# Loading the last 81 weight slabs four at a time instead of two

**Trace summary.** One profiled execution on the slowest core, in us unless ns is written; L12 is line 12 of the kernel. 1 busy time (PEld: TensorE's weight loads), 2 busy tenths in 40 slices (PEclk: granted clock), 3 DMA queues, 4 the chain that ended last, 5 costly groups with the idle time before them and its releaser, 6 DMA issues.

```text
span 499.1 us, 6521 instructions; the slowest of 8 cores (494.1 to 499.1 us)
## 1 busy us (share of the span) xinstructions
PE 466.5 (93%) x2209; PEld 270.2 (54%) x2209; DVE 186.2 (37%) x214; ACT 182.3 (37%) x232; POOL 46.8 (9%) x65
## 2 busy tenths in 40 slices
PE   1979999999999999999999999999999999999663
PEld 1756656665566556556556556438888733333111
DVE  2757747656573833521441015281110011100101
ACT  4765187665767560150250032353232100012100
POOL 1620133222322120000000000000000000000000
PEclk9989999999999999999999999999999999999999
DMA  7979997796669769978779899999999999999993
GB/s 210 311 227 305 340 319 241 221 323 253 226 249 302 274 220 315 359 242 302 271 223 302 280 319 337 329 336 344 339 326 341 332 343 341 349 345 341 348 314 130
DMA packets 33448, 147.62 MB, mean 296 GB/s; under 512 B 3844, under 2 KB 4996, under 8 KB 25992
## 3 DMA queue, kind: packets, MB, share of 16 engines
q1 hardware_dynamic: 32408, 146.28, 87.3%
q10 hardware_dynamic: 1008, 0.92, 0.7%
HBM read 146.66 MB, written 0.52 MB: 295 GB/s over the span
## 4 chain that ended last, share of the span: by engine, by line
PE 84%; DMA 10%; SPq 3%; DVE 1%; issue 0%; ACT 0%; DVEq 0%; ACTq 0%
PE bank L664 33%; PE bank L654 12%; PE bank L655 11%; PE bank L656 11%; DMA stages<-w_slabs 10%; PE bank L677 3%; PE bank L690 3%; PE bank L678 3%; PE bank L679 3%; SPq L561 3%; PE bank L705 1%; PE bank L772 1%; PE bank L774 1%; PE bank L773 1%; PE bank L793 1%; PE bank L797 1%
## 5 line engine op out<-in xcount | busy, mean ns | idle before, releaser
L654 PE MATMUL bank<-act,w_hl 128*128 128x512 f32 x256 | 105.3, 411 | 14.5 <-DVE act L1013 10.9
L655 PE MATMUL bank<-act,w_hl 128*128 128x512 f32 x256 | 101.6, 397 | 0.0
L656 PE MATMUL bank<-act,w_hl 128*128 128x512 f32 x256 | 101.2, 395 | 0.0
L664 PE MATMUL bank<-stages,x_own 128*64 128x512 f32 x396 | 92.1, 600 | 0.0
L654 PEld LDWEIGHTS bank<-act,w_hl 128*128 128x128 f32 x256 | 49.0, 192 | 45.5 <-issue 36.0
L1006 DVE TENSOR_TENSOR w_hl<-stages,w_hl 128x1024 fp32r<-128x1024 f32 x37 | 46.1, 1253 | 61.7 <-ACT w_hl L836 61.4
L656 PEld LDWEIGHTS bank<-act,w_hl 128*128 128x128 f32 x256 | 49.1, 192 | 10.9
L655 PEld LDWEIGHTS bank<-act,w_hl 128*128 128x128 f32 x256 | 49.3, 192 | 9.6 <-issue 0.2
L836 ACT CAST w_hl<-stages 128x1024 fp32r<-128x1024 f32 x37 | 38.2, 1040 | 39.5 <-DMA stages<-w_slabs 17.0
L664 PEld LDWEIGHTS bank<-stages,x_own 128*64 128x64 f32 x396 | 25.7, 136 | 49.5 <-issue 49.5
L1082 DVE SCALAR_TENSOR_TENSOR xc<-xr_pad,cols,xc 128x512 f32<-128x512 f32 x32 | 27.3, 852 | 3.9 <-DVE xr_pad L1073 1.4
(11 more groups left out here) (205 smaller groups left out, 490.5 us busy)
## 6 DMA issues: line engine op xcount, KB each, us to landing
stages<-w_slabs SPq DMA_DIRECT2D x132, 512.0 KB, 7.1
stages<-w_pairs SPq DMA_DIRECT2D x21, 1024.0 KB, 24.3
late_stages<-w_pairs SPq DMA_DIRECT2D x11, 1024.0 KB, 21.0
lru_stages<-w_pairs SPq DMA_DIRECT2D x7, 1024.0 KB, 20.1
ring_stages<-w_pairs SPq DMA_DIRECT2D x6, 1024.0 KB, 24.2
lru_stages<-w_slabs SPq DMA_DIRECT2D x10, 512.0 KB, 6.7
stages<-xT SPq DMA_DIRECT2D x8, 512.0 KB, 12.2
late_stages<-w_slabs SPq DMA_DIRECT2D x8, 512.0 KB, 9.6
```

The source lines that it names most:

```text
L654: pe.matmul(dst, hi, act[:, k, 0, :], start=k == 0, stop=False)
L655: pe.matmul(dst, hi, act[:, k, 1, :], start=False, stop=False)
L656: mm = pe.matmul(dst, lo, act[:, k, 0, :], start=False, stop=k == KC - 1)
L664: mm = pe.matmul(dst[a * OWN:(a + 1) * OWN, :], own, slab[:, a * SEQ:(a + 1) * SEQ], start=k == 0, stop=last)
```

**Starting point.**

| what | value |
|---|---|
| time, median of 3 runs | 499.41 us (498.38 to 500.0) |
| the profiled execution's own time | 500.6 us |
| its span on the slowest core (core 5) | 499.1 us |
| spans of all cores | 494.1 to 499.1 us |
| PE busy | 466.5 us, 93% of the span |
| DVE, ACT busy | 186.2 us, 182.3 us |
| main queue q1 | 146.28 MB, 87.3% of the 16 engines' span |
| chain that ended last | PE 84%, DMA 10%, SyncE's issuing 3% |

**Reference program.**

```python
h = rms_norm(x, norm_g[l])
proj = jnp.einsum('bsd,de->bse', h, w_in[l])
q, k, v, g_attn, xr, g_lru, m_attn, m_lru = jnp.split(proj, split_points, axis=-1)
...
ua = jnp.einsum('bse,ed->bsd', ya, w_up_attn[l])
ub = jnp.einsum('bse,ed->bsd', yb, w_up_lru[l])
merged = jax.nn.sigmoid(m_attn) * ua + jax.nn.sigmoid(m_lru) * ub
x = x + jnp.einsum('bsd,de->bse', merged, w_out[l])
pg = jax.nn.sigmoid(jnp.einsum('bsd,de->bse', rms_norm(x, ple_norm_g[l]), w_ple_gate[l]) + b_ple_gate[l])
x = x + jnp.einsum('bsk,kd->bsd', p[l], w_ple[l]) * pg
```

**Change tried.** The loads behind the last v slab are now of 1, 2, 2, then nineteen times 4, then 2, 2, 1 and 1 slabs. A load of four takes four adjacent slots, and its source is laid out with 16 KB in one piece per partition. Three ring areas are joined, so that a row may go from one to the next. Of all rows of adjacent slots, the one whose youngest slab is oldest is taken; the rule is the same as before for loads of one and two. The bytes and the computation are the same.

```diff
+TAIL_LOADS = [1, 2, 2] + [4] * 19 + [2, 2, 1, 1]
...
-    last = NW - 2 - (NW - V_AT[KC - 2]) % 2
-    loads += [(("w", w), ("w", w + 1)) for w in range(V_AT[KC - 2], last, 2)] + [(("w", w),) for w in range(last, NW)]
+    loads.append((("w", V_AT[KC - 2]), ("w", V_AT[KC - 1])))
+    w = V_AT[KC - 1] + 1
+    for count in TAIL_LOADS:
+        loads.append(tuple(("w", w + c) for c in range(count)))
+        w += count
     return loads
...
+BESIDE = {("stage", STAGES - 1): ("tok", 0), ("lru", 2): ("own", 0), ("merged", 0): ("x1g", 0),
+          ("ring0", 1): ("ring1", 0), ("ring1", 1): ("ring2", 0)}
...
+def row_of(s, count):
+
+    row = [s]
+    while len(row) < count:
+        row.append(BESIDE.get(row[-1], (row[-1][0], row[-1][1] + 1)))
+    return row
...
-        if len(load) == 2:
-            at = min((s for s in age if BESIDE.get(s, (s[0], s[1] + 1)) in age),
-                     key=lambda s: max(age[s], age[BESIDE.get(s, (s[0], s[1] + 1))]))
-            taken = [at, BESIDE.get(at, (at[0], at[1] + 1))]
-        else:
-            taken = [min(age, key=lambda s: age[s])]
+        rows = [row_of(s, len(load)) for s in age]
+        taken = min((row for row in rows if all(s in age for s in row)), key=lambda row: max(age[s] for s in row))
...
-                    src = w_pairs[PAIRS.index(load)] if load in PAIRS else w_slabs[SINGLES.index(load)]
+                    src = {1: w_slabs, 2: w_pairs, 4: w_quads}[len(load)][{1: SINGLES, 2: PAIRS, 4: QUADS}[len(load)].index(load)]
                 sy.dma_start(slots_at(load[0], len(load)), src).then_inc(loaded[LOAD_SLOT[i]], 16)
```

More of the change, by code:

```diff
@@ L144 @@
 PAIRS = [load for load in LOADS if len(load) == 2 and SLABS[load[0][1]][0] != "rows"]
+QUADS = [load for load in LOADS if len(load) == 4]
 ROWS_PAIRS = [load for load in LOADS if len(load) == 2 and SLABS[load[0][1]][0] == "rows"]
@@ L209, in assign_slots @@
     return slot_of, before, last_in
-BESIDE = {("stage", STAGES - 1): ("tok", 0), ("lru", 2): ("own", 0), ("merged", 0): ("x1g", 0)}
 SLOT, BEFORE, LAST_ITEM = assign_slots()
@@ L326, with layer @@
 TAKE_BY_DVE = [g for g in range(len(GROUPS)) if g not in TAKE_BY_ACT]
-def layer(nc, w_slabs, w_pairs, x_rows, xT, x_own_in, pT_own, cols_in, bias_in, w_gates_in, valid_in, out):
+def layer(nc, w_slabs, w_pairs, w_quads, x_rows, xT, x_own_in, pT_own, cols_in, bias_in, w_gates_in, valid_in, out):
     ctx = ExitStack()
@@ L1209, in build_program @@
     layer(nc, dram("w_slabs", [len(SINGLES), P, SLAB]), dram("w_pairs", [len(PAIRS), P, 2 * SLAB]),
+          dram("w_quads", [len(QUADS), P, 4 * SLAB]),
           dram("x_rows", [XT_SLABS // 2, P, 2 * SLAB]),
@@ L1221, in lay_out_weights @@
     w_pairs = np.empty((len(PAIRS), P, 2, SLAB), np.float32)
-    places = [(w, slabs[i, :, a]) for slabs, loads in ((w_slabs, SINGLES), (w_pairs, PAIRS))
+    w_quads = np.empty((len(QUADS), P, 4, SLAB), np.float32)
+    places = [(w, slabs[i, :, a]) for slabs, loads in ((w_slabs, SINGLES), (w_pairs, PAIRS), (w_quads, QUADS))
               for i, load in enumerate(loads) for a, (_, w) in enumerate(load)]
@@ L1234, in lay_out_weights @@
         place[:] = rows[k * P:(k + 1) * P, col:col + SLAB]
-    return w_slabs.reshape(-1, P, SLAB), w_pairs.reshape(-1, P, 2 * SLAB)
+    return w_slabs.reshape(-1, P, SLAB), w_pairs.reshape(-1, P, 2 * SLAB), w_quads.reshape(-1, P, 4 * SLAB)
 def kernel(x, p, norm_g, w_in, q_norm_g, k_norm_g, conv_w, conv_b, lru_wr, lru_br, lru_wi, lru_bi, lru_lambda,
@@ L1240 @@
     f = lambda a: np.asarray(a, dtype=np.float32)
-    w_slabs, w_pairs = lay_out_weights(*(f(a)[0] for a in (w_in, w_up_attn, w_up_lru, w_out, w_ple_gate, w_ple)))
+    w_slabs, w_pairs, w_quads = lay_out_weights(*(f(a)[0] for a in (w_in, w_up_attn, w_up_lru, w_out, w_ple_gate, w_ple)))
     per_chunk = lambda v: f(v).reshape(-1, P).T
@@ L1264 @@
         own = xs[end - OWN:end].reshape(OWN, 2, 2, SEQ).transpose(2, 0, 1, 3).reshape(P, 2, SEQ)
-        in_maps.append({"w_slabs": w_slabs, "w_pairs": w_pairs, "x_rows": np.ascontiguousarray(x_rows),
+        in_maps.append({"w_slabs": w_slabs, "w_pairs": w_pairs, "w_quads": w_quads, "x_rows": np.ascontiguousarray(x_rows),
                         "xT": np.ascontiguousarray(xT), "x_own_in": np.ascontiguousarray(own),
```

**Outcome.** Run time went up by 2.2%.

| what | before | after |
|---|---|---|
| time, median | 499.52 us (4 runs) | 511.31 us (4 runs) |
| ratio, 95% interval | | 1.0221 [1.0175, 1.0267] |
| profiled execution's own time | 500.6 us | 508.87 us |
| its span, slowest core | 499.1 us (core 5) | 507.3 us (core 6) |
| spans of all cores | 494.1 to 499.1 us | 499.5 to 507.3 us |

The account below looks back on a forecast made before the run. The prediction took the weights' transfer to bound the kernel's end. Piece rate and work after the last landing counted 0, load issue 1.5 us: 499.4 + 1.5 = 500.9 us, range 497.0 to 506.0.

Parts of the forecast that it names:

- The bound: Kernel's end: transfer of the weights sets the time, DMA engines at share 1.00 and 343 GB/s, 1.53 us per slab.
- The rate of larger pieces: Tail loads: pieces of 16 KB move no faster than those of 8 KB; counted 0.
- The way to the other side: Tail's 81 slabs: larger pieces raise 343 to 350 GB/s, giving 2.5 us back, 496.9 us; faster by over 0.3%: 0.22.
- The work behind the last landing: Kernel's end: the last loads stay small, so matmuls after the last slab lands stay 1.09 us; counted 0.
- The issue of loads: While v slabs are used: a load of four waits for four adjacent free slots, eating the thin backlog; 1.5 us lost.
- a fifth of one step: Estimated loss from later loads while v slabs are used: 1.5 us, where slots come free 7.56 us apart.
- The slower side: Whole kernel: slower by over 0.3%, chance 0.45.
- A second load of four that waits: While v slabs are used: if a second quad waits too, the DMA engines run dry; no size of its own.

**Why the prediction was wrong.**

The main cause of the measured outcome: while TensorE works through the rows and v slabs, slots (the buffers of one slab each) come free only every 7.6 us, when it is done with v slabs 9, 11 and 13, and at 1.53 us a slab the queue of loads must be filled at least five slabs ahead of each such moment. The change puts fewer slabs into it (slab 193 instead of 198 ahead of v slab 9, 201 instead of 208 ahead of v slab 13), the DMA engines run dry, and since the transfers set the end, almost none of the idle time is made good: 9.8 us of transfer are missing between 360 and 410 us, of a loss of 2.2% [1.75%, 2.67%], about 11 us. In all eight kernels of this document the order by rate in that stretch, from 335 GB/s before down to 260, is the order by ratio, save for the three that lost least (317 to 317.5 GB/s, 0.27 to 0.52%), which can't be told apart by it.

- **The bound.** It was said that the kernel ends when the last slab has landed, at a rate of 343 GB/s. That held: from 410 to 480 us all cores move 337 to 345 GB/s in the kernel before, the changed one and the two made from the kernel before (its rings opened late; each two pairs waiting together).
- **The rate of larger pieces, counted as 0.** Held. Rates behind 410 us are equal, and with every load of four split into two transfers of 8 KB pieces, with the same waits, the ratio is 1.0241 [1.0189, 1.0293], against 1.0221 [1.0175, 1.0267] with the 16 KB pieces. "DMA: Bandwidth & Descriptors" (the Trainium skill, section "Measured") advises transfers of 1 MiB and more for at least 75% of the peak, from a measurement with one core loading and GpSimd issuing. This case doesn't contradict it: the pairs of 1 MiB ran at 343 GB/s and the loads of 2 MiB at no more. The way to the other side, 2.5 us from faster pieces, was priced over 81 slabs where the loads of four carry 76; nothing of it was seen.
- **The work behind the last landing, counted as 0.** Half right. In the slowest core's chain TensorE still ran 10.52 us behind the last load of four, and ended some 1.7 us later than the last landing alone would have had it. Those 1.7 us go with a lower clock (first sixteen matmuls 5.35 us, and 3.65 us in another core at a clock of 1.00), and core 2, at 507.2 us only 0.1 us shorter, had a clock of 1.00 there. And with pairs at the end instead of fours nothing was gained (1.0036 [1.0004, 1.0067] against 1.0027 [0.9991, 1.0062]), so it carries none of the result that could be measured.
- **The issue of loads, counted as "a fifth of one step, 1.5 us".** Here the prediction fails. The mechanism was named: a load of four waits for its last slot, and a second one may wait too, with issues in steps of 7.56 us against a backlog of 7.5 us at the least. The size was not worked out but guessed: 1.5 us, where some 11 us were lost. The landing rows say that the kernel before was already at the edge (7.5 us from issue to landing at the least, against steps of 7.56); then each slab that isn't issued ahead of a step costs 1.53 us in full, and nothing of "a fifth" is left. Held against the slots, the change is 5 slabs short ahead of v slab 9 and 7 ahead of v slab 13. The two aren't added: what stays dry in one stretch can't run dry again, and 7 slabs x 1.53 = 10.7 us is an estimate of the whole. The same estimate for each kernel that was run, against its ratio (the part above 1, times 499.5 us), has the order right and single sizes off by up to some 2 us:

  | kernel | most slabs short | estimate, us | measured, us |
  |---|---|---|---|
  | changed | 7 | 10.7 | 11.0 |
  | its slots and waits, each load of four as two pairs | 7 | 10.7 | 12.0 |
  | the same, each pair with its own wait | 5 | 7.7 | 9.4 |
  | before, rings opened late | 4 | 6.1 | 4.0 |
  | before, each two pairs with a joint wait | 2 | 3.1 | 2.6 |
  | fours only from slab 214 on | 1 | 1.5 | 1.3 |
  | the same, and pairs at the end | 1 | 1.5 | 1.8 |

- **Why the slabs are missing.** The prediction had the load of four wait for its own last slot. That is the smaller part. The prediction also read the issues of the kernel before as at 387.92 us and next at 395.48, and passed over the ring load at 388.35, one of those that the change puts behind an lru load. With the fours' slots but each pair waiting for itself the ratio was still 1.0188 [1.0151, 1.0225]. The larger part is that the assignment is another: a load of four finds no row in a single ring, an area of two slots, so the slots of the area lru, held by v slabs 10 to 13, come ahead of ring slots that are free, and in a queue that issues in order everything behind waits too. With the kernel before changed only in this, the rings opened late, 0.81% [0.49%, 1.14%] were lost; with only the joint wait added, 0.52% [0.30%, 0.73%]. Counted in slots, the seven slabs missing ahead of v slab 13 are four in rings, two by the joint wait and one in tok, a slot of its own that goes out of use with the single load at the front. The five ahead of v slab 9 are two by the joint wait, tok, and stages 0 and 1, which were free but now belong to a load of four behind the one that waits. Only tok is missing in the two kernels with fours behind the v slabs (1.0027 and 1.0036); stages 0 and 1 had no run of their own.
- **Without the wait the loss goes.** With loads of four only from slab 214 on, issued when the v slabs are done, the ratio was 1.0027 [0.9991, 1.0062], though twelve of nineteen such loads were left.
- **The range and the chances.** The slower side was held likeliest, but the range ended at 506.0 us. A second load of four that waits was named, but the sum priced a fifth of one step, and the range at most 6.6 us above the kernel before; two stretches dry for 7.2 and 2.5 us, as in the slowest core, were not priced. That the direction came out as the likeliest is owed to the mechanism that was named; the size was not.

**What to carry to other kernels.**

Where a queue issues in order and the transfers set the end, write down for each moment at which buffers come free which load is the last that can be issued ahead of it, before and after the change; the largest of the differences times the time of one slab is an estimate of the loss (here right within some 2 us in seven kernels), where the backlog is no longer than the step. A coarser load changes two things, the wait for its own buffers and the buffers that the allocator picks, and the second can be the dearer one: look at the first load in the queue whose buffers are held by the slow stage, and at what free buffers stand behind it. Where buffers come free faster than they are filled (here behind the v slabs, 0.9 us of matmuls for a slab against 1.53 us of transfer) coarse loads did no measurable harm, and brought no gain either.

**What the runs showed of the hardware.**

A core's rate of 343 GB/s isn't the most that its DMA engines can do. In the changed kernel, where the cores had dry stretches, core 2 moved 426 GB/s right between two of them:

```profile
378.00:385.00 7.00, 7.00 (x56) 5.95 (x56) 0.00 (x0) 1.37 (x2) 0.00 (x0) 1.00 0.40 138
385.00:392.00 7.00, 7.00 (x55) 5.71 (x54) 0.00 (x0) 1.37 (x2) 0.00 (x0) 1.00 1.00 426
392.00:398.00 6.00, 6.00 (x78) 4.67 (x78) 0.69 (x1) 0.69 (x1) 0.00 (x0) 1.00 0.26 87
```

Core 3 reached 405 and core 4 391 GB/s between 378 and 385 us; in the kernel before, core 2 had 344 GB/s from 378 to 385 and 320 from 385 to 392. A share of 1.00 thus says that the engines have work, not that they run at their own limit. "HBM Reference" (the Trainium skill, section "Specifications (TRN2)") says that two cores share the bandwidth of a memory domain, about 358 GB/s each when both stream and about 425 for one alone; 343 and 426 agree with it. Core 3 fits the part of the other core: 405 GB/s while core 2 had 138, and 75 while core 2 had 426. That it is the other core of the pair, and that it stood idle at the same moment, isn't shown, as each core's times count from its own start. Faster transfers made a little of the dry time good: (426 - 343) / 343 x 7 = 1.7 us in core 2, while over 360 to 410 us the median core still missed 9.8 us.

The granted clock in the changed kernel's tail was lower too in core 6. TensorE had waited 3.03 us for the load of four that landed at 490.91 us and took up work at 491.05. The clock was 1.00 to 492 us and then 0.50, the lower of its two levels, 1.2 GHz, from 493 to 495:

```profile
491.00:492.00 1.00, 0.95 (x6) 0.47 (x8) 0.00 (x0) 0.00 (x0) 0.00 (x0) 1.00 0.96 344
493.00:494.00 1.00, 1.00 (x4) 0.30 (x2) 0.00 (x0) 0.00 (x0) 0.00 (x0) 0.50 0.91 315
491.05 5.35 PE L678 MATMUL bank<-late_stages,x1g 128*64 128x512 f32 x16 [3.03 <-DMA late_stages<-w_quads]
```

The same sixteen matmuls took 3.65 us in core 5, which had waited 2.96 us for that load and had a clock of 1.00 from 490 to 500 us:

```profile
490.13 3.65 PE L678 MATMUL bank<-late_stages,x1g 128*64 128x512 f32 x16 [2.96 <-DMA late_stages<-w_quads]
```

So an estimate of what the lower clock cost core 6 is 5.35 - 3.65 = 1.7 us of its 10.52 for ten slabs. In core 5 of the kernel before it was 1.00 from 400 to 490 us. Why the one core lost its clock and the other didn't stays open.
